# Attention core taken by pairs of heads, with products alternating between halves of the array and a ring of four probability buffers

### Which function is being tuned?

```python
def _attend(q, k, v, bias, valid):
    s = jnp.einsum('bqhd,bkhd->bhqk', q, k, preferred_element_type=jnp.float32)
    s = s * (ATT_DH ** -0.5) + bias[None]
    if valid is not None:
        s = jnp.where(valid, s, NEG_INF)
    p = jax.nn.softmax(s, axis=-1)
    return jnp.einsum('bhqk,bkhd->bqhd', p.astype(v.dtype), v)
```

### What was edited?

Heads are handled in pairs. The scores of both heads of a pair are issued alternately, one on the upper and one on the lower 64 rows of the array, and so are their products with the values, on the left and right 64 columns. Probabilities, turned probabilities and raw biases get four buffers instead of two. The scores of the next pair stand in TensorE's queue ahead of this pair's turns; VectorE and ScalarE go through both heads' first steps and then both heads' second steps. The mixed products of a pair count as one event. The prepared bias keeps its two buffers, and the bank for turned probabilities stays single.

```diff
+    RING = 4
-        probs, pt = place("k_probs", [P, 2, KEYS]), place("k_pt", [P, 2, KT, P])
+        probs, pt = place("k_probs", [P, RING, KEYS]), place("k_pt", [P, RING, KT, P])
...
-            for n in range(2, len(ITEMS)):
+            for n in range(RING, len(ITEMS)):
                 fetch_bias(n)
-                if n < 2 + LATE_RING:
-                    c.w.fetch(sp, STARTS[4] + n - 2)
+                if n < RING + LATE_RING:
+                    c.w.fetch(sp, STARTS[4] + n - RING)
...
+            def scores(step):
+                if step:
+                    pe.wait_ge(s["topped"], 2 * step)
+                if step < PAIRS:
+                    for first, cols in ((0, slice(0, PAST)), (PAST, slice(OWN_AT, T))):
+                        for n in (2 * step, 2 * step + 1):
+                            r = slice(n % 2 * DH, (n % 2 + 1) * DH)
+                            w = cols.stop - cols.start
+                            m = pe.matmul(score_bank(n)[:, first:first + w], qt[r, step, DEC_S:], kt[r, step, cols])
+                            if first:
+                                m.then_inc(s["scored"], 1)
+                    return
...
+            def mix(step):
+                if step < PAIRS:
+                    pe.wait_ge(s["pt_made"], 2 * step + 2)
+                    if step >= 2:
+                        pe.wait_ge(s["kept"], kept_of(("own", step - 2)))
                     for i in range(KT):
+                        for n in (2 * step, 2 * step + 1):
+                            r = slice(n % 2 * DH, (n % 2 + 1) * DH)
+                            m = pe.matmul(ps[r, 6 + step % 2, :P], v[:, i, n * DH:(n + 1) * DH], pt[:, n % RING, i, :],
+                                          start=i == 0, stop=i == KT - 1, tile_position=(0, r.start))
                     m.then_inc(s["mixed"], 1)
                     return
...
-            for n in range(len(ITEMS) + 2):
-                if n < len(ITEMS):
-                    scores(n)
-                if 1 <= n <= len(ITEMS):
-                    turn(n - 1)
-                if n >= 2:
-                    mix(n - 2)
+            scores(0)
+            for step in range(TURNS):
+                if step + 1 < TURNS:
+                    scores(step + 1)
+                turn(2 * step)
+                if step:
+                    mix(step - 1)
+                turn(2 * step + 1)
+            mix(TURNS - 1)
...
+            for step in range(TURNS):
+                exponential(2 * step)
+                exponential(2 * step + 1)
+                keep_turned(2 * step)
+                if step:
+                    keep_outs([("own", step - 1)])
+                keep_turned(2 * step + 1)
+            keep_outs([("stream", p) for p in range(PAIRS)])
...
+            for step in range(TURNS):
+                add_bias(2 * step)
+                add_bias(2 * step + 1)
+                normalise(2 * step)
+                normalise(2 * step + 1)
```

More of the change, by code:

```diff
@@ L1194, in attention @@
         kc, vc = place("k_kc", [P, PAIRS, CACHE]), place("k_vc", [P, CACHE // P, D])
-        mask, raw, bias = place("k_mask", [P, KEYS]), place("k_raw", [P, 2, KEYS]), place("k_bias", [P, 2, KEYS])
+        mask, raw, bias = place("k_mask", [P, KEYS]), place("k_raw", [P, RING, KEYS]), place("k_bias", [P, 2, KEYS])
         qz = place("k_qz", [P, PAIRS, 2 * DEC_S])
-        names = ("q_done", "cache_in", "raw_in0", "raw_in1", "mask_in", "biased", "scored", "topped",
+        names = ("q_done", "cache_in", "raw_in0", "raw_in1", "raw_in2", "raw_in3", "mask_in", "biased", "scored", "topped",
                  "exped", "inverse", "scaled", "turned", "pt_made", "mixed", "kept", "qz", "rms", "q_made")
         s = {n: sem(f"k_{n}") for n in names}
-        raw_in = [s["raw_in0"], s["raw_in1"]]
+        raw_in = [s["raw_in0"], s["raw_in1"], s["raw_in2"], s["raw_in3"]]
         block = ctx.enter_context(nc.Block())
@@ L1212, in width, with mixed_of, kept_of @@
             return KEYS if x[0] == "own" else KEYS_S
+        TURNS = len(ITEMS) // 2
+        def mixed_of(x):
+            return x[1] + 1 + (PAIRS if x[0] == "stream" else 0)
+        def kept_of(x):
+            return x[1] + 1 if x[0] == "own" else PAIRS + 2 * (x[1] + 1)
         OUTS = [("own", p) for p in range(PAIRS)] + [("stream", p) for p in range(PAIRS)]
@@ L1229, in fetch_bias @@
                 kind, h = ITEMS[n]
-                if n >= 2:
-                    sp.wait_ge(s["biased"], n - 1)
+                if n >= RING:
+                    sp.wait_ge(s["biased"], n - RING + 1)
                 src = a["bias_own"][h] if kind == "own" else a["bias_stream"][h]
-                sp.dma_start(raw[:, n % 2, :width(ITEMS[n])], src).then_inc(raw_in[n % 2], 16)
+                sp.dma_start(raw[:, n % RING, :width(ITEMS[n])], src).then_inc(raw_in[n % RING], 16)
             c.banks.full(sp, ("kv", 3, NT - 1))
@@ L1238, in _ @@
             sp.dma_start(mask, a["mask"]).then_inc(s["mask_in"], 16)
-            for n in range(2):
+            for n in range(RING):
                 fetch_bias(n)
@@ L1274, in _ @@
                 pe.wait_ge(c.banks.emptied[n % BANKS], n // BANKS + 1)
[L1276 to L1288, removed]
+            def scores(step):
[10 more added lines that the diff above has]
+                    return
+                pe.wait_ge(s["qz"], 3)
+                pe.wait_ge(s["cache_in"], 32)
+                for n in (2 * step, 2 * step + 1):
+                    out = score_bank(n)
                     for j in range(4):
-                        p = 4 * h + j
-                        r = slice(j * 2 * DEC_S, (j + 1) * 2 * DEC_S)
+                        p, r = 4 * (n - HEADS) + j, slice(j * 2 * DEC_S, (j + 1) * 2 * DEC_S)
                         pe.matmul(out[r, :CACHE], qz[:, p, :], kc[:, p, :], tile_position=(0, r.start))
+                    for j in range(4):
+                        p, r = 4 * (n - HEADS) + j, slice(j * 2 * DEC_S, (j + 1) * 2 * DEC_S)
                         m = pe.matmul(out[r, CACHE:KEYS_S], qz[:, p, :], kt[:, p, SAMPLE_AT:OWN_AT],
                                       tile_position=(0, r.start))
-                m.then_inc(s["scored"], 1)
+                    m.then_inc(s["scored"], 1)
             def turn(n):
-                kind, h = ITEMS[n]
                 pe.wait_ge(s["scaled"], n + 1)
@@ L1304, in turn @@
                     e = min(P, w - i)
-                    m = pe.transpose(turn_bank[:e, i:i + P], probs[:, n % 2, i:i + e], c.ident)
+                    m = pe.transpose(turn_bank[:e, i:i + P], probs[:, n % RING, i:i + e], c.ident)
                 m.then_inc(s["turned"], 1)
[L1308 to L1315, removed]
+            def mix(step):
[3 more added lines that the diff above has]
+                        pe.wait_ge(s["kept"], kept_of(("own", step - 2)))
@@ L1316, in mix @@
                     for i in range(KT):
-                        m = pe.matmul(out, v[:, i, h * DH:(h + 1) * DH], pt[:, n % 2, i, :], start=i == 0,
-                                      stop=i == KT - 1, tile_position=(0, h % 2 * DH))
+                        for n in (2 * step, 2 * step + 1):
+                            r = slice(n % 2 * DH, (n % 2 + 1) * DH)
+                            m = pe.matmul(ps[r, 6 + step % 2, :P], v[:, i, n * DH:(n + 1) * DH], pt[:, n % RING, i, :],
+                                          start=i == 0, stop=i == KT - 1, tile_position=(0, r.start))
@@ L1319, in mix @@
                     m.then_inc(s["mixed"], 1)
                     return
[L1321 to L1329, removed]
@@ L1331, in _ @@
-            for n in range(len(ITEMS) + 2):
-                if n < len(ITEMS):
-                    scores(n)
-                if 1 <= n <= len(ITEMS):
-                    turn(n - 1)
-                if n >= 2:
-                    mix(n - 2)
[L1339 to L1344, removed]
+                for n in (2 * step, 2 * step + 1):
+                    pe.wait_ge(s["pt_made"], n + 1)
+                    for j in range(4):
+                        p = 4 * (n - HEADS) + j
+                        before_it = OUTS[OUT["stream", p] - 2]
+                        pe.wait_ge(s["kept"], kept_of(before_it))
+                        out = ps[:, 6 + p % 2, :2 * DEC_S]
+                        f, cols = slice(p * P, (p + 1) * P), slice(j * 2 * DEC_S, (j + 1) * 2 * DEC_S)
+                        for i in range(CACHE // P):
+                            pe.matmul(out, vc[:, i, f], pt[:, n % RING, i, cols], start=i == 0, stop=False)
+                        pe.matmul(out, v_s[:, f], pt[:DEC_S, n % RING, CACHE // P, cols], start=False, stop=True
+                                  ).then_inc(s["mixed"], 1)
@@ L1387, in exponential @@
                 act.wait_ge(s["topped"], n + 1)
-                act.activation(probs[:, n % 2, :w], probs[:, n % 2, :w], ACT.Exp, scale=-1.0, bias=top[:, n:n + 1],
+                at = probs[:, n % RING, :w]
```

(31 more changed lines are left out.)

### What does the profiler show before the change?

The page is one execution under the profiler, slowest core; times in us unless marked ns, Lnnn a source line. Parts: engine busy times, 40 slices in busy tenths (PEclk is TensorE's granted clock), DMA queues, the critical chain, the costliest instruction groups (busy, mean ns, idle before and its releaser), DMA issues. The chain is left out here.

```text
span 1305.7 us, 20519 instructions; the slowest of 8 cores (1293.0 to 1305.7 us)
## 1 busy us (share of the span) xinstructions
PE 1253.6 (96%) x8593; PEld 1203.1 (92%) x8593; DVE 418.9 (32%) x777; ACT 410.5 (31%) x732; POOL 354.2 (27%) x168
## 2 busy tenths in 40 slices
PE   5996999999998999999999999999899999999997
PEld 5976999999998999999999999999899986799997
DVE  3381125252544463221222212237511014422213
ACT  4863353535323332211222212225312213420001
POOL 3544212121303333332333232324332104200000
PEclk9998999999998999999999999999899997989999
DMA  8403212120105322222222222222421157357882
GB/s 248 138 32 97 65 33 65 34 65 33 33 33 179 98 72 74 70 77 81 65 80 67 81 65 82 66 81 81 126 88 42 66 173 248 119 167 267 269 267 80
DMA packets 38042, 134.11 MB, mean 103 GB/s; under 512 B 4224, under 2 KB 6528, under 8 KB 37664
## 3 DMA queue, kind: packets, MB, share of 16 engines
q1 hardware_dynamic: 37952, 132.81, 32.2%
HBM read 129.97 MB, written 4.78 MB: 103 GB/s over the span
## 5 line engine op out<-in xcount | busy, mean ns | idle before, releaser
L158 POOL TENSOR_TENSOR w_lo<-w_raw,w_hi 128x1024 fp32r<-128x1024 f32 x130 | 311.6, 2400 | 700.8 <-ACT w_hi L152 700.6
L220 PE MATMUL ps<-a_hi,w_hi 128*128 128x328 f32 x1104 | 350.6, 318 | 12.1 <-PEq L106 12.1
L221 PE MATMUL ps<-a_hi,w_lo 128*128 128x328 f32 x1104 | 347.8, 315 | 0.0
L222 PE MATMUL ps<-a_lo,w_hi 128*128 128x328 f32 x1104 | 346.2, 314 | 0.0
L220 PEld LDWEIGHTS ps<-a_hi,w_hi 128*128 128x128 f32 x1104 | 209.5, 190 | 16.4 <-issue 15.7
L221 PEld LDWEIGHTS ps<-a_hi,w_lo 128*128 128x128 f32 x1104 | 209.7, 190 | 0.7
L222 PEld LDWEIGHTS ps<-a_lo,w_hi 128*128 128x128 f32 x1104 | 209.8, 190 | 0.0
L152 ACT CAST w_hi<-w_raw 128x1024 fp32r<-128x1024 f32 x130 | 135.0, 1043 | 179.3 <-PE ps L222 144.0
L220 PE MATMUL ps<-b_hi,w_hi 128*128 128x328 f32 (+1 forms) x520 | 167.3, 322 | 16.6 <-DVE b_lo L500 10.6
L221 PE MATMUL ps<-b_hi,w_lo 128*128 128x328 f32 (+1 forms) x520 | 165.8, 319 | 0.0
L222 PE MATMUL ps<-b_lo,w_hi 128*128 128x328 f32 (+1 forms) x520 | 164.8, 317 | 0.0
(11 more groups left out here) (193 smaller groups left out, 1561.5 us busy)
## 6 DMA issues: line engine op xcount, KB each, us to landing
w_raw<-in_weights SPq DMA_DIRECT2D x158, 512.0 KB, 3.6
w_late<-in_weights SPq DMA_DIRECT2D x56, 512.0 KB, 4.8
k_raw<-in_bias_own SPq DMA_DIRECT2D x16, 320.0 KB, 3.6
res<-in_x_band SPq DMA_DIRECT2D x1, 2624.0 KB, 12.5
res<-in_x_band SPq DMA_DIRECT2D x4, 656.0 KB, 9.3
res<-in_x_prefix SPq DMA_DIRECT2D x4, 384.0 KB, 8.4
k_kc<-in_cache_kt SPq DMA_DIRECT2D x1, 1024.0 KB, 13.1
k_vc<-in_cache_v_rows SPq DMA_DIRECT2D x1, 1024.0 KB, 15.7
```

Of the source, the lines that this page charges most:

```text
L158: pool.tensor_tensor(self.lo[:, u % W_RING, :], self.raw[:, u % RAW_RING, :], f32(self.hi[:, u % W_RING, :]), ALU.subtract).then_inc(self. ...
L220: pe.matmul(out, w_hi, x_hi, start=first, stop=False)
L221: pe.matmul(out, w_lo, x_hi, start=False, stop=False)
L222: return pe.matmul(out, w_hi, x_lo, start=False, stop=last)
```

### How fast was the old version?

| what | value |
|---|---|
| median of 3 runs | 1307.72 us (1305.46 to 1369.5) |
| the profiled execution's own span, slowest core (core 2) | 1305.7 us (cores: 1293.0 to 1305.7) |
| TensorE busy over the span | 1253.6 us, 96% |
| VectorE, ScalarE, GpSimd busy | 418.9, 410.5, 354.2 us |
| attention core: first score product | 1072.8 us |
| attention core: first product of the stream's scores | 1131.0 us |
| attention core: first product of the output projection | 1148.1 us |
| granted clock, 1109 to 1119 us | 1.00 |
| granted clock, 1142 to 1152 us | 0.50 |
| DMA, 1072 to 1082 us | 323 GB/s, share 0.91 |
| one bias load, one weight unit, to landing | 3.6 us, 4.8 us |

### Faster or slower?

Run time went down by 0.74%.

| what | before | after |
|---|---|---|
| median of 4 runs | 1306.59 us | 1297.22 us |
| ratio, with 95% interval | 1 | 0.9926 (0.9912 to 0.9939) |
| the profiled execution's span, slowest core | 1305.7 us (core 2) | 1292.5 us (core 1) |
| heads: first score product to last product of a prompt head with the values | 59.5 us | 49.0 us |
| of that, at the granted clock of 0.50 | 10.2 us | 2.7 us |

The last four lines are medians over the eight cores, taken from the starts of the TensorE records and from the granted clock of each trace. The ratio leaves out the one slow execution among the four of each kernel (1369.5 and 1451.06 us). The kernel is faster by 0.7%, some 10 us, and all of it lies in the sixteen prompt heads: what follows them is as long as before.

A forecast was written before the change was run, and what follows sets the result against it. The prediction took TensorE as the limit before and a chain through ScalarE, 5.6 us a pair, after. Between about 13 us saved and nothing, for half-clock pairs, it took 6 us: 1301 us, between 1287 and 1314.

The forecast's parts named there:

- The chain lasts 5.6 us: In each pair of prompt heads: exponential, reciprocal and normalise, turn, product, second turn, copy and hand-overs in series, 5.6 us.
- The loads allow about the same, 2.6 us a head: In the prompt heads: loading 832 KB a head at 320 GB/s takes 2.6 us, about the chain's pace.
- The clock decides the rest: In the prompt heads: with TensorE idle for 30% of each pair, half-clock stretches may return, making a pair about 8.2 us.
- The 13 us: In the sixteen prompt heads: about 13 of their 58 us saved if no pair runs at half clock.
- The stream's part stays as it is: In the attention core, from the heads' last product to the output projection: claimed unchanged.

### Why was the prediction right?

The forecast was a small gain, 6 us, from 1307 to 1301 us, with a range of 1287 to 1314; 1297.22 us was measured, and the ratio of 0.9926 makes it 9.7 us. The main cause of the outcome: products on different halves of the array run at the same time, which takes 2.4 us off TensorE's 6.4 us a pair of heads, and a new chain through ScalarE gives back about 1.1 us of that, because a pair then lasts 5.1 us and not 4.0.

- **Alternating halves overlap.** Said from two heads that ran so by chance before the change. Right, and right in size: a pair's scores were priced at 1.35 us and took 1.35, its product with the values at 1.25 and took 1.31. With both heads of a pair put on one half and the same buffers, they took 2.42 and 2.40 us, and the kernel 1.0038 of the time before. There the products with the values stood head by head in the queue; in that order but on two halves they took 2.02 us. The Trainium skill states in "TensorEngine Tiling (Array Packing)", section Key Properties, that tiles of the array operate independently; the traces agree, by 1.35 against 2.42 and 1.31 against 2.40 us.
- **TensorE's gain does not reach the end in full, because ScalarE copies the second turned head before it exponentiates the next pair.** Right. With the exponential of the next pair's first head moved ahead of that copy, and the weight loads put behind the biases, TensorE's wait of 1.11 us for the normalised head disappeared, a pair took 4.54 us, and the sixteen heads 41.5 us instead of 47.8 of the changed kernel on the same chip; with the loads moved alone they had taken 48.1 on another. The same page of the Trainium skill says in its section PSUM Bottleneck that after a fourfold speedup of TensorE the copying out of PSUM may become the bottleneck; here, where two halves made these products 1.8 times as fast, it was this copy's place in ScalarE's queue, since ScalarE itself was busy for only 3.28 of the 5.09 us.
- **The chain lasts 5.6 us.** Mis-sized: 5.09 us where nothing disturbs it. The reciprocal and normalise were priced at 1.0 us with the 0.85 us that the normalise took while GpSimd prepared a bias; in the undisturbed pair it took 0.55, as in all 57 cases of the trace after in which GpSimd was not at work. The hand-overs were smaller as well: the exponential starts 0.1 us before the end that the trace gives to the copy.
- **The loads allow about the same, 2.6 us a head.** Not the limit: with the weight loads taken out from between the biases, successive pairs of the slowest core ran at 5.09 us each, the chain's length, but the heads' median (48.1 us against 47.8 and 49.0) and the ratio (0.9932 against 0.9923) did not improve.
- **The clock decides the rest, and half of the gain was written off for it.** This is the step that missed. The forecast took the middle between 13 us saved, with no pair at half clock, and nothing saved, with half of the pairs at it (by its own prices, 8.2 and 5.6 us a pair, that case saves 3 us). The changed kernel spent 2.7 us of its heads' 49.0 at the granted clock of 0.50, the kernel before 10.2 us of 59.5. TensorE idles for a fifth of each pair now, and the clock stayed up over nearly all of them.
- **The start.** The 13 us were the heads' whole 58 us less eight bare pairs of the new length, and so counted as won what the old heads took beyond eight pairs of 6.4 us, some 7 us. This did not come back: beyond eight pairs of 6.41 us the heads before took 8.2 us, beyond eight of 5.09 the heads after take 8.3. How this time divides into the filling of the chain, waits for biases and half clock was not taken apart.
- **The size.** Eight pairs of 6.4 us against eight of 5.1 are 10.4 us; the heads got shorter by 10.5. That the forecast came as near as 6 us is in part luck, as its misses go against each other: the chain priced 0.5 us a pair too long took some 4 us from it and the half written off for the clock 6.5, while the start counted as won added some 7.
- **The stream's part stays as it is.** Right: from the heads' last product to the output projection 12.2 us before and 12.3 after on the slowest core of either trace (75.3 less 63.1, 64.2 less 51.9).

The early bias loads, which come with the four buffers, earn nothing by themselves: four raw buffers and their loads alone, on the kernel before, gave 0.9997.

### What carries over to other kernels?

Two products that each use half of the array cost about one if they are issued side by side on different halves, as here 1.35 us for two heads' scores against 1.28 for one's; look for instruction forms with 64 rows or 64 columns and for a place in the trace where two of them already meet. Then price the chain of the other engines at its own length before counting TensorE's gain: here some 9 of 19 us did not arrive, and one exponential moved ahead of a copy in ScalarE's queue, with the weight loads behind the biases, took another 6.3 us off the heads, of which only 4.0 reached the next stage, as the moved loads held up stores that it waits for.

### What did the runs show of the hardware?

Products need not be direct neighbours in the queue. The kernel before issued the 512-column and the 128-column product of one head, then those of the next head on the other rows. Its trace has all four records of the 512-column products (two heads, two records each) from 1072.80 us, 1.14 us in all, and only then the 128-column ones of both:

```profile
1073.73 0.42 PE L1285 MATMUL ps<-k_kt,k_qt 64*128 64x128 f32 x4
```

So the second head's first product began some 0.9 us before the first head's second, which stands ahead of it in the queue. The Trainium skill says in "TensorE: Matmul & The Clock Gate", section The mechanism, that matmuls start and end strictly in the order of the queue; in this trace, with different rows and two records to an instruction, their starts do not. How far ahead this reaches has an end: with five products on one half of the columns in front of five on the other, the twenty records took 2.02 us, where alternated ones took 1.31 and those on one half, in the same order, 2.40.
